# Small experts of a two-layer mixture computed in windows of 32 slots, their result mixed into rows expert by expert, and a weight ring of thirteen slots

## The chip, the cores and the metric

The kernel runs on one core of one Trainium2 chip, in one launch. The metric is the device time of that launch in microseconds (us), the median of three runs. All data are 32-bit floats. The engines are called PE (TensorE matmul), PEld (its weight loads), DVE (VectorE), ACT (ScalarE), POOL (GpSimd) and SP (SyncE, which issues the loads of weights).

## The reference, cut to what matters

The program is two blocks of two layers over 256 tokens of width 1024. Only the first block's mixture of small experts (`hier_moe`, once in each of its two layers) is touched. Each token goes to two of 32 experts, and its row is the weighted sum of their results:

```python
hg = silu(einsum('td,edf->tef', xt, w_gate)) * einsum('td,edf->tef', xt, w_up)   # f = 256
y  = y + einsum('tef,efd->td', hg * wg[..., None], w_down)                       # d = 1024
x  = layer_norm(DN_ALPHA * x + y, ln2_g[layer], ln2_b[layer])
```

There are 32 experts, each with a gate and an up matrix of 1024 x 256 and a down matrix of 256 x 1024, 1 MB each: 96 matrices in a layer. With the inputs drawn here, the most tokens that an expert gets is 25 in the first layer and 26 in the second (counted from the reference's routing on its own inputs).

## The kernel before, in words

**Routing and gathering.** The router picks experts. `sparse_experts` ranks the 512 (token, expert) pairs so that each expert owns a run of consecutive slots, and builds one-hot matrices `G` from tokens to slots. PE turns `G` (eight transposes, L2614) into `spread`, which is kept for the end, gathers the rows of the tokens into slot columns `e_xg` with two passes of 16 products (L2624), and after that idle products keep PE busy (L153). Then the experts start.

**One expert** (`SmallExperts`, W = 64): a window of 64 slot columns, copied by ACT from `e_xg` (L2118), is the stationary operand, and gate and up stream past it in 32 half-products a pass (L2010; the expert's two halves are called `first` and `second`). ACT applies silu (L2122), DVE multiplies (L2158), PE transposes the rows twice (L2031, `turn`), ACT copies, PE multiplies by down (L2041, `third`), ACT copies (L2125), PE transposes four times (L2050, `turn_out`) and DVE writes the slot columns `e_outT` (L2140). PE's order is: first(x+1), turn(x), turn_out(x-1), second(x+1), third(x). Where an expert has more than 64 tokens, another branch (`wide`) runs; here none does. ACT and DVE run a loop unrolled six times, PE is written out.

**After the last expert** all engines join, and `mix_slots` (then the last part of `sparse_experts`) transposes the slot columns back (L2768), weights each slot and splits it in a high and a low part (L2793, L2800), and multiplies by `spread` (L2777). Then DVE adds to the rows of `x` (L2806 in layer 1, L2808 in layer 2), and the norm follows. In layer 2 the first two weight tiles of the next mixer are split (ACT L135, DVE L139, from `meanwhile`) between the join and the mixing.

**Weights** come through a ring of nine 1 MB slots. For the small experts two of the three `weights_high` buffers are lent to it, which makes eleven. SP issues the loads strictly in order (L3595), each waiting until the tile that had its slot is marked used (`ring.used`). The order is gate 0, up 0, then gate(x+1), up(x+1), down(x). `second` marks two tiles used, `third` one. The two lent buffers come first in the order, and they are free only when the projection that ends the mixer (L160 to L162) is done; it uses four tiles of the ring and runs from the join after the mixer (about 92 us in layer 1).

Of the kernel before, what the change touches and what calls it, by code (L numbers as in the profile page):

```python
# [50 lines left out]
class WeightRing:  # L51
# [4 lines left out]
    def __init__(self, core):  # L56
        self.nc = core.nc
        self.buf, self.lows = core.sb_twice("weight_ring", [P, RING, SLOT])
        self.spare, self.highs = core.sb_twice("weights_high", [P, HIGHS, SLOT])
        self.full = [core.new_sem(f"weights_full_{i}") for i in range(RING + HIGHS)]  # L60
        self.used = core.new_sem("weights_used")
        self.high_ready, self.split_ready = core.new_sem("high_parts_ready"), core.new_sem("weights_split")
        self.loaded = [0] * (RING + HIGHS)
        self.place, self.last, self.before, self.target = {}, {}, {}, {}
        self.tiles = 0
        self.split_tiles = []
        self.plan = []

    def view(self, n, kt, cols):
        slot = self.place.get(n, n % RING)  # L70
        part = self.buf[:, slot, 0:kt * cols] if slot < RING else self.spare[:, slot - RING, 0:kt * cols]
        return part.rearrange("p (k n) -> p k n", k=kt)
# [6 lines left out]
    def lend_highs(self, p0, n):  # L79
# [3 lines left out]
        slots = extra + [(p0 + i) % RING for i in range(RING)]  # L83
        for slot in extra:
            self.last[slot] = self.split_tiles[-1]
        for i in range(n):
            slot = slots[i % len(slots)]
            self.place[p0 + i] = slot
            self.take_slot(p0 + i, slot)
# [1862 lines left out]
class SmallExperts:  # L1952

    W = 64

    def __init__(self, c, p0, n, unroll, xg, outT, tiles, landed, used, cnt, off):
        self.c, self.p0, self.n, self.unroll, self.xg, self.outT = c, p0, n, unroll, xg, outT
        self.gate_tile, self.down_tile = tiles
        self.landed, self.used, self.cnt, self.off = landed, used, cnt, off
        assert unroll % 2 == 0  # L1960
        self.x = c.S[:, 0, :, :].rearrange("p k t -> p (k t)")[:, 0:2 * KD * self.W].rearrange("p (b k s) -> p b k s", b=2, k=KD)
        self.wide_x = c.S[:, 1, :, :]
        flat = c.xT[:, :, :].rearrange("p k t -> p (k t)")
        self.out_rows = flat[:, 0:512]
        self.wide_hidden = flat[:, 1024:2048].rearrange("p (b m t) -> p b m t", b=2, m=2)
        spare = c.spare_x[:, :, :].rearrange("p k t -> p (k t)")
        self.hidden = spare[:, 0:2 * self.W].rearrange("p (m s) -> p m s", m=2)
        self.primed = spare[:, 640:642]
        self.squashed_rows, self.hidden_rows = spare[0:self.W, 1536:1792], spare[:, 1792:2048]
        self.wide_squashed = spare[:, 1024:1536].rearrange("p (m t) -> p m t", m=2)  # L1970
        self.windowed, self.squash_done, self.rows_ready = c.sig("small_window"), c.sig("small_squashed"), c.sig("small_hidden_rows")
        self.turned, self.hidden_ready = c.sig("small_turned"), c.sig("small_hidden")
        self.rows_copied, self.out_turned, self.written = c.sig("small_rows_copied"), c.sig("small_out_turned"), c.sig("small_written")
        self.wide_act, self.wide_dve = c.sig("wide_slots_act"), c.sig("wide_slots_dve")
        self.each = {self.windowed: 1, self.squash_done: 1, self.rows_ready: 1, self.turned: 1, self.hidden_ready: 1,
                     self.rows_copied: 1, self.out_turned: 1, self.written: 1, self.wide_act: 2, self.wide_dve: 2}
# [6 lines left out]
    def of(self, signal, x, i, part=None):  # L1983

        each = self.each[signal]
        return signal.sem, each * self.unroll * i + (self.base[signal] + each * x + (each if part is None else part))

    def load_count(self, eng, x, i):
        return eng.value_load(self.cnt[0:1, bass.ds(x + self.unroll * i, 1)], min_val=0, max_val=TOK)

    def by_width(self, eng, x, i, small, wide, count=None):

        if count is None:
            count = self.load_count(eng, x, i)
# [5 lines left out]
    def offset(self, eng, x, i):  # L2000
        return eng.value_load(self.off[0:1, bass.ds(x + self.unroll * i, 1)], min_val=0, max_val=SLOTS)

    def gate_and_up(self, x, k0, k1):
# [3 lines left out]
        gate, up = (self.c.ring.view(self.gate_tile(x) + a, KD, CH) for a in range(2))  # L2007
# [6 lines left out]
    def first(self, pe, x):  # L2014
        pe.wait_ge(*self.of(self.windowed, x, 0))
        if x >= 2:
            pe.wait_ge(*self.of(self.rows_ready, x - 2, 0))
# [4 lines left out]
    def second(self, pe, x):  # L2022
        self.gate_and_up(x, KD // 2, KD).then_inc(self.c.ring.used, 2)

    def turn(self, pe, x):
        pe.wait_ge(*self.of(self.rows_ready, x, 0))
        if x >= 2:
            pe.wait_ge(*self.of(self.hidden_ready, x - 2, 0))
        blocks = self.hidden_rows.rearrange("s (f m) -> s m f", m=2)
        for m in range(2):  # L2030
            last = self.c.nc.tensor.transpose(self.c.psum[:, 2 + x % 2, m * P:(m + 1) * P], blocks[:, m, :], self.c.ident[:, :])  # L2031
        last.then_inc(self.turned.sem, 1)

    def third(self, pe, x):
        nc, psum, W = self.c.nc, self.c.psum, self.W
        pe.wait_ge(*self.of(self.hidden_ready, x, 0))
        self.landed(pe, self.down_tile(x), 0)
        wt = self.c.ring.view(self.down_tile(x), 2, D)
        for m in range(2):
            for h in range(2):  # L2040
                last = nc.tensor.matmul(psum[h * W:(h + 1) * W, 4 + x % 2, :], self.hidden[:, m, :], wt[:, m, h * 512:(h + 1) * 512],  # L2041
                                        start=(m == 0), stop=(m == 1))
        last.then_inc(self.c.ring.used, 1)

    def turn_out(self, pe, x):
        pe.wait_ge(*self.of(self.rows_copied, x, 0))
        if x >= 2:
            pe.wait_ge(*self.of(self.written, x - 2, 0))
        for j in range(4):
            last = self.c.nc.tensor.transpose(self.c.psum[:, 6 + x % 2, j * P:(j + 1) * P], self.out_rows[:, j * P:(j + 1) * P], self.c.ident[:, :])  # L2050
        last.then_inc(self.out_turned.sem, 1)

    def wide_first(self, pe, x):
        nc, psum = self.c.nc, self.c.psum
        pe.wait_ge(*self.of(self.wide_act, x, 0, 1))
        pe.wait_ge(*self.of(self.wide_dve, x, 0, 1))
        for a, bank in ((0, 0), (1, 2)):
            wt = self.c.ring.view(self.gate_tile(x) + a, KD, CH)[:, :, :].rearrange("p k (f m) -> p k m f", m=2)
            for m in range(2):
                for k in range(KD):  # L2060
                    last = nc.tensor.matmul(psum[:, bank + x % 2, m * TOK:(m + 1) * TOK], wt[:, k, m, :], self.wide_x[:, k, :],
                                            start=(k == 0), stop=(k == KD - 1))
        last.then_inc(self.c.ring.used, 2)
        pe.wait_ge(*self.of(self.wide_dve, x, 0))

    def wide_third(self, pe, x):
        nc, psum = self.c.nc, self.c.psum
        if x >= 1:
            pe.wait_ge(*self.of(self.written, x - 1, 0))
        self.landed(pe, self.down_tile(x), 0)  # L2070
        wt = self.c.ring.view(self.down_tile(x), 2, D)
        for k in range(KD):
            for m in range(2):
                last = nc.tensor.matmul(psum[:, 4 + k // 2, (k % 2) * TOK:(k % 2 + 1) * TOK], wt[:, m, k * P:(k + 1) * P],
# [438 lines left out]

# [1288 lines left out]
```

## Time and profile before

| | us |
|---|---|
| median of 3 runs | 2313.65 (2313.26 to 2318.51) |
| the profiled execution, device time | 2317.6 |
| its span from first to last instruction | 2315.9 |
| PE busy | 2153.6 (93%) |
| DVE busy | 812.1 (35%) |
| ACT busy | 669.3 (29%) |

The 1.7 us between device time and span lie outside all instructions. All clock times below are microseconds from the start of that span. Layer 1's experts run from about 154 to 391, layer 2's from about 611 to 851. Each row of a timeline gives start, duration, engine, line, operation and tiles, and in brackets how long the engine was idle before and what it waited for. "issue" is a wait for nothing that the profile shows. A row of the stretches gives its bounds and length, then the busy time of PE, PEld, DVE, ACT and POOL with their instructions, the granted PE clock as a share of 2.4 GHz, the busy share of the DMA engines, and GB/s. A 32-bit product is recorded as two MATMUL rows with two LDWEIGHTS.

### The profile page before, as it was taken

How to read it: one execution, taken by the hardware profiler on the slowest of the kernel's cores; microseconds unless marked ns; L12 is line 12 of the kernel's file. 1: busy time of each engine (PE TensorE's matmuls, PEld its weight loads, DVE VectorE, ACT ScalarE, POOL GpSimd, SP SyncE). 2: the span in 40 equal slices, each digit the busy share in tenths (PEclk: the TensorE clock that was granted, in tenths of full speed). 3: DMA queues.
4: the chain of work that ended last, by engine and by line, in shares of the span. 5: the costliest groups of instructions: out<-in, count | busy, mean ns of one | idle time of the engine just before them, and what ended most of it. 6: DMA issues, size and time to landing. Idle time of an engine off the chain costs nothing.

```text
span 2315.9 us, 47748 instructions
## 1 busy us (share of the span) xinstructions
PE 2153.6 (93%) x19825; PEld 1642.6 (71%) x19825; DVE 812.1 (35%) x1483; ACT 669.3 (29%) x1151; POOL 70.3 (3%) x122
## 2 busy tenths in 40 slices
PE   7899898998998989898999998989999999999997
PEld 6675555977654559887999897876667676676775
DVE  5541112665411126974566688540000000000002
ACT  4422222463332234554333346420000000000002
POOL 0100000101000002000000200000000000000000
PEclk9999999998999999999999999999999999999999
DMA  6079999601799986333454642419999999999993
GB/s 233 22 279 418 418 419 346 169 1 34 313 420 418 419 315 176 115 128 127 146 182 152 190 164 87 145 38 330 391 371 393 378 378 399 369 377 398 369 386 123
DMA packets 196759, 610.08 MB, mean 263 GB/s; under 512 B 11472, under 2 KB 87072, under 8 KB 163728
## 3 DMA queue, kind: packets, MB, share of 16 engines
q1 hardware_dynamic: 190688, 590.84, 67.8%
q0 software_dynamic: 5248, 13.25, 2.5%
q8 instruction: 211, 3.46, 0.6%
q10 hardware_dynamic: 560, 2.10, 0.2%
q14 instruction: 52, 0.43, 0.1%
HBM read 605.11 MB, written 1.05 MB: 262 GB/s over the span
## 4 chain that ended last, share of the span: by engine, by line
PE 75%; DVE 11%; DMA 6%; ACT 3%; issue 3%; DVEq 1%; ACTq 0%; POOLq 0%
PE psum L2269 18%; PE psum L2274 12%; PE psum L2010 8%; PE psum L160 7%; PE psum L162 7%; PE psum L161 7%; DMA weight_ring<-in_moe_w_up_dram 6%; PE psum L2041 3%; DVE weight_ring_rounded L139 2%; PE psum L959 2%; ACT scores L993 1%; PE psum L2050 1%; PE psum L945 1%; PE psum L2777 1%; PE psum L2306 1%
## 5 line engine op out<-in xcount | busy, mean ns | idle before, releaser
L2269 PE MATMUL psum<-weight_ring,weights_high 128*32 128x512 f32 (+2 forms) x4608 | 478.1, 470 | 0.0
L2274 PE MATMUL psum<-weight_ring,weights_high 128*32 128x256 f32 (+1 forms) x2304 | 445.5, 346 | 0.0
L2274 PEld LDWEIGHTS psum<-weight_ring,weights_high 128*32 128x32 f32 x2304 | 242.7, 110 | 54.8 <-issue 1.0
L2010 PE MATMUL psum<-weight_ring,scores 128*64 128x256 f32 x1632 | 228.2, 395 | 39.8 <-issue 28.4
L2269 PEld LDWEIGHTS psum<-weight_ring,weights_high 128*32 128x32 f32 x4608 | 184.1, 110 | 85.1 <-issue 41.1
L2274 PE MATMUL psum<-weight_ring,xT_high 128*32 128x256 f32 x1056 | 232.2, 379 | 0.0
L2269 PE MATMUL psum<-weight_ring,xT_high 128*32 128x256 f32 (+1 forms) x2112 | 231.5, 486 | 0.0
L2010 PEld LDWEIGHTS psum<-weight_ring,scores 128*64 128x64 f32 x1632 | 130.4, 140 | 127.7 <-issue 88.8
L160 PE MATMUL psum<-xT_high_rounded,weights_high_rounded 128*128 128x256 f32 x768 | 216.8, 282 | 2.2 <-DVE xT_rounded L392 1.4
L162 PE MATMUL psum<-xT_high_rounded,weight_ring_rounded 128*128 128x256 f32 x768 | 216.2, 281 | 0.0
L2378 DVE TENSOR_TENSOR xT<-xT,psum 128x768 f32<-128x768 f32 (+1 forms) x24 | 21.8, 910 | 512.4 <-PE psum L2274 374.1
L161 PE MATMUL psum<-xT_rounded,weights_high_rounded 128*128 128x256 f32 x672 | 189.3, 282 | 0.0
L139 DVE TENSOR_TENSOR weight_ring_rounded<-weight_ring,weights_high_rounded 128x2048 fp32r<-128x2048 f32 (+3 forms) x76 | 159.7, 2113 | 65.6 <-ACT weights_high_rounded L135 65.0
L135 ACT ACTIVATE weights_high_rounded<-weight_ring 128x2048 fp32r<-128x2048 f32 (+3 forms) x76 | 133.4, 1767 | 48.5 <-PE psum L162 41.8
L160 PEld LDWEIGHTS psum<-xT_high_rounded,weights_high_rounded 128*128 128x128 f32 x768 | 144.6, 188 | 3.6 <-DVE xT_rounded L392 1.6
L2140 DVE COPY e_outT<-psum 128x512 f32 x64 | 44.3, 692 | 290.3 <-PE psum L2050 290.3
L162 PEld LDWEIGHTS psum<-xT_high_rounded,weight_ring_rounded 128*128 128x128 f32 x768 | 144.5, 188 | 0.0
L2274 PEld LDWEIGHTS psum<-weight_ring,xT_high 128*32 128x32 f32 x1056 | 114.8, 110 | 37.3
L2365 ACT ACTIVATE xT_high<-psum 128x768 f32<-128x768 f32 (+1 forms) x24 | 18.6, 776 | 414.9 <-PE psum L2306 414.9
L160 PE MATMUL psum<-weights_high_rounded,xT_high_rounded 128*128 128x512 f32 (+3 forms) x336 | 122.4, 364 | 14.5 <-DVE weight_ring_rounded L139 6.5
L161 PEld LDWEIGHTS psum<-xT_rounded,weights_high_rounded 128*128 128x128 f32 x672 | 126.5, 188 | 0.5
L161 PE MATMUL psum<-weight_ring_rounded,xT_high_rounded 128*128 128x512 f32 (+3 forms) x336 | 120.9, 360 | 0.0
(582 smaller groups left out, 3277.1 us busy)
## 6 DMA issues: line engine op xcount, KB each, us to landing
weight_ring<-in_moe_w_down_dram SPq DMA_DIRECT2D x142, 1024.0 KB, 9.1
weight_ring<-in_moe_w_up_dram SPq DMA_DIRECT2D x116, 1024.0 KB, 9.7
weight_ring<-in_moe_w_gate_dram SPq DMA_DIRECT2D x114, 1024.0 KB, 10.3
weight_ring<-in_moe_w_gate_dram SPq DMA_DIRECT2D x32, 768.0 KB, 6.5
weight_ring<-in_moe_w_up_dram SPq DMA_DIRECT2D x32, 768.0 KB, 4.5
weight_ring<-in_w_in_dram SPq DMA_DIRECT2D x20, 1024.0 KB, 8.5
weights_high<-in_moe_w_gate_dram SPq DMA_DIRECT2D x14, 1024.0 KB, 14.9
weights_high<-in_moe_w_up_dram SPq DMA_DIRECT2D x12, 1024.0 KB, 13.0
```

What stands on the lines that cost most here:

```text
L135: self.ring.nc.scalar.activation(self.high, self.whole, ACT.Copy).then_inc(self.ring.high_ready, 1)
L139: self.ring.nc.vector.tensor_tensor(self.low, self.whole, self.high.bitcast(F32), ALU.subtract).then_inc(self.ring.split_ready, 1)
L160: nc.tensor.matmul(out, lh, rh, start=start, stop=False)
L161: nc.tensor.matmul(out, lh, rl, start=False, stop=False)
L162: return nc.tensor.matmul(out, ll, rh, start=False, stop=stop)
L945: last = nc.tensor.transpose(c.psum[:, 4 + g % 2, a * P:(a + 1) * P], S[:, u % 4, place(i), s * P:(s + 1) * P], c.ident[:, :])
L959: last = nc.tensor.matmul(c.psum[:, 6 + u % 2, at:at + P], PT[g % PTS][:, a * P:(a + 1) * P], wide, start=(s == 0), stop=(s == kts[j] - 1))
L2010: last = self.c.nc.tensor.matmul(psum[at:at + W, x % 2, 0:CH], self.x[:, x % 2, k, :], w[:, k, :], start=(k == 0), stop=(k == k1 - 1), ski ...
L2041: last = nc.tensor.matmul(psum[h * W:(h + 1) * W, 4 + x % 2, :], self.hidden[:, m, :], wt[:, m, h * 512:(h + 1) * 512], start=(m == 0), st ...
L2140: nc.vector.tensor_copy(self.outT[:, :, bass.ds(o, W)].rearrange("p (h j) s -> p j h s", h=2), c.psum[:, 6 + y % 2, :].rearrange("p (j h s ...
L2269: last = nc.tensor.matmul(psum[32 * q:32 * q + 32, bank + c0 // 512, 0:c1 - c0], slots(q), w[:, c0:c1], start=start, stop=stop, skip_group ...
L2274: last = nc.tensor.matmul(psum[96:P, bank + c0 // 512, at:at + rest], slots(q, True), w[:, main:], start=start and at == 0, stop=stop, ski ...
```

## The change

For the small experts alone:

1. The window is 32 slots (W = 32). Gate and up are each split in two halves of the hidden columns, so that one product writes 32 partitions and 128 columns, and four of them stand side by side; down gives four blocks of 32 partitions and 256 columns. An expert of more than 32 tokens takes an additional arm (`wide`) after its small one, which does slots 0 to 255 anew with zeros in place of the first 32 slots' weights.
2. The result is mixed into the rows of all tokens at once: DVE builds a weighted one-hot matrix per expert (`choose`), PE transposes it with the hidden rows (three transposes), and `mix` adds 8 products an expert (32 rows deep, 128 x 256) into four PSUM banks that stay open over all experts. `turn_out`, the write of slot columns, the eight transposes of `G`, `sum_slots`, and `mix_slots` are gone for these layers.
3. The ring has thirteen slots: two new buffers (`e_more`, free from the join at the mixer's end on) come first, then the nine, then the two lent ones. The load order is gate, up, down of each expert in turn, and all three tiles are marked used together, after the down product and the branch (`release`).
4. ACT and DVE are written out for all 32 experts, where they had a loop. The large experts of the second block keep their way.

```diff
 class SmallExperts:
-    W = 64
+    W = 32
...
+        slots = own + [(p0 + i) % RING for i in range(RING)] + extra
...
         for k in range(k0, k1):
-            for w, at in ((up, 0), (gate, W)):
-                last = self.c.nc.tensor.matmul(psum[at:at + W, x % 2, 0:CH], self.x[:, x % 2, k, :], w[:, k, :],
+            for q, (w, m) in enumerate(((up, 0), (up, 1), (gate, 0), (gate, 1))):
+                last = self.c.nc.tensor.matmul(psum[q * W:(q + 1) * W, 4 + x % 2, 0:P], self.x[:, x % 2, k, :], w[:, k, m, :],
...
+    def mix(self, pe, x):
+        psum, W = self.c.psum, self.W
+        pe.wait_ge(*self.of(self.S_ready, x))
+        pe.wait_ge(*self.of(self.rows_copied, x))
+        for t in range(TT):
+            for h in range(4):
+                last = self.c.nc.tensor.matmul(psum[:, h, t * 256:(t + 1) * 256], self.S[h * W:(h + 1) * W, x % 2, t, :],
+                                               self.rows[h * W:(h + 1) * W, x % 2, :], start=(x == 0 and t == 0), stop=(x == self.n - 1),
+                                               skip_group_check=True)
...
+    def tensor(self, pe):
         for x in range(-1, self.n):
             if x + 1 < self.n:
                 self.first(pe, x + 1)
             if x >= 0:
                 self.turn(pe, x)
+            if x >= 2:
+                self.mix(pe, x - 1)
+            if x + 1 < self.n:
+                self.second(pe, x + 1)
+            if x >= 0:
+                self.down(pe, x)
+                if x == 0:
+                    self.mix(pe, 0)
+                self.by_width(pe, x, lambda: self.release(x), lambda: self.wide(pe, x))
+        self.mix(pe, self.n - 1)
...
+            if n in ring.begin:
+                sp.wait_ge(*ring.begin[n])
...
-                            pe.wait_ge(*taken)
                             idle_products(c, pe, 16, 4)
```

On PE, at the third expert of layer 1, one turn of the loop stood like this before (L2061 and L2074 are the branch that is not taken, TENSOR_LOAD reads the expert's count):

```order
L1989 TENSOR_LOAD e_cnt_i
L1989 ISA x2
L2010 MATMUL psum<-weight_ring,scores 64x256 [waits weights_full_3,weights_full_4,small_hidden_rows,small_window]
L2010 MATMUL psum<-weight_ring,scores 64x256 x7
L2031 MATMUL psum<-ident,xT_high 128x128 [waits small_hidden,small_hidden_rows]
L2031 MATMUL psum<-ident,xT_high 128x128
L2050 MATMUL psum<-ident,xT 128x128 [waits small_rows_copied]
L2050 MATMUL psum<-ident,xT 128x128 x3
L1995 COMPARE_AND_BRANCH
L2010 MATMUL psum<-weight_ring,scores 64x256 x8
```

And the same engine and place in the changed kernel (L2025 gate and up, L2047 and L2049 the three transposes, L2069 the mixing, L2059 down, L2078 the release):

```order
L2025 MATMUL psum<-weight_ring,scores 32x128 x15
L2047 MATMUL psum<-ident,xT_high 128x128 [waits experts_hidden,small_spread,small_chosen,experts_hidden_rows]
L2049 MATMUL psum<-ident,xT_high 128x128 x2
L2069 MATMUL psum<-xT,xT_high 128x256 [waits small_rows_copied,small_spread]
L2069 MATMUL psum<-xT,xT_high 128x256 x7
L2025 MATMUL psum<-weight_ring,scores 32x128 x16
L2059 MATMUL psum<-weight_ring,xT_high 32x256 [waits weights_full_3,experts_hidden]
L2059 MATMUL psum<-weight_ring,xT_high 32x256 x7
L2005 TENSOR_LOAD e_cnt_i
L2005 ISA x2
L2010 COMPARE_AND_BRANCH
L2078 MATMUL psum<-ones,ident 32x1 x2
```

The count is now read right before its one branch, the transposes of the output are gone, and the branch that is skipped holds 60 products.

On SP, the first loads behind the projection's four tiles of layer 1 stood like this before, all of them behind the two of `weights_high`:

```order
L3595 DMA weight_ring<-in_ab_w_o_dram 128x4x512 [waits weights_used] x4
L3595 DMA weights_high<-in_moe_w_gate_dram 128x2048 [waits weights_used]
L3595 DMA weights_high<-in_moe_w_up_dram 128x2048 [waits weights_used]
L3595 DMA weight_ring<-in_moe_w_gate_dram 128x2048 [waits weights_used]
L3595 DMA weight_ring<-in_moe_w_up_dram 128x2048 [waits weights_used]
```

In the changed kernel they wait first for the join at the mixer's end, and the lent buffers come last:

```order
L3638 DMA weight_ring<-in_ab_w_o_dram 128x4x512 [waits weights_used] x4
L3638 DMA e_more<-in_moe_w_gate_dram 128x2048 [waits stage_ended_without_pool]
L3638 DMA e_more<-in_moe_w_up_dram 128x2048 [waits stage_ended_without_pool]
L3638 DMA weight_ring<-in_moe_w_down_dram 128x2048 [waits weights_used]
L3638 DMA weight_ring<-in_moe_w_gate_dram 128x2048 [waits weights_used]
```

So seven loads stand ahead of everything that waits for the projection.

## Rows read from the trace of the kernel before

**Rows 1.** Stretches of layer 1: busy time of each engine, clock, DMA.
```profile
92.00:119.00 27.00, 24.84 (x105) 19.99 (x104) 9.58 (x9) 6.73 (x7) 8.63 (x12) 0.94 0.20 46
...
169.00:384.00 215.00, 192.70 (x1378) 108.22 (x1376) 33.17 (x60) 59.01 (x150) 0.00 (x0) 0.98 1.00 411
```

**Rows 2.** Loads as SP issues them: start, duration, tile.
```profile
119.16 0.34 SPq L3595 DMA_DIRECT2D weights_high<-in_moe_w_gate_dram  x1
...
157.75 0.33 SPq L3595 DMA_DIRECT2D weights_high<-in_moe_w_gate_dram  x1
...
168.76 0.33 SPq L3595 DMA_DIRECT2D weight_ring<-in_moe_w_down_dram  x1
...
360.99 0.80 SPq L3595 DMA_DIRECT2D weight_ring<-in_moe_w_down_dram  x2
...
625.45 0.33 SPq L3595 DMA_DIRECT2D weight_ring<-in_moe_w_down_dram  x1
...
817.47 0.81 SPq L3595 DMA_DIRECT2D weight_ring<-in_moe_w_down_dram  x2
```

**Rows 3.** Loads issued at 360.99, then 817.47: size, us from issue to landing.
```profile
weight_ring<-in_moe_w_down_dram SPq DMA_DIRECT2D x1, 1024.0 KB, 21.3
...
weight_ring<-in_moe_w_down_dram SPq DMA_DIRECT2D x1, 1024.0 KB, 21.5
```

**Rows 4.** The chain that ended last, around one expert of layer 1: start, us.
```profile
251.76 1.88 PE psum L2010 x16
...
253.65 1.94 PE psum L2041 x8
255.59 1.73 PE psum L2010 x16
257.32 0.44 PE psum L2031 x2
```

**Rows 5.** PE's timeline in layer 1, a gap of PE; ACT's, the window copy.
```profile
278.48 2.87 PE L2010 MATMUL psum<-weight_ring,scores 128*64 128x256 f32 x16 [3.31 <-issue]
...
253.05 0.64 ACT L2118 ACTIVATE scores<-e_xg 128x512 f32 x1 [1.41 <-issue]
```

**Rows 6.** The DMA queue of instructions, from 150 to 400 us.
```profile
q8 instruction: 39, 0.64, 1.0%
```

**Rows 7.** The chain at the end of layer 1's and layer 2's experts.
```profile
379.90 1.95 PE psum L2010 x16
...
390.23 0.67 PE psum L2050 x4
...
403.95 1.22 DVE x L2806
...
850.08 0.67 PE psum L2050 x4
...
853.05 2.43 DVE weight_ring_rounded L139 x2
...
866.26 1.22 DVE x L2808
```

**Rows 8.** The timeline between the router and layer 1's first expert.
```profile
141.59 1.09 PE L2614 MATMUL psum<-ident,weights_high_rounded 128*128 128x128 f32 x8 [0.79 <-DVEq L2586]
...
146.69 5.26 PE L2624 MATMUL psum<-weights_high_rounded,scores_rounded 128*128 128x512 f32 x20 [0.95 <-DVE probs_turned_rounded L2700]
...
154.03 3.67 PE L2010 MATMUL psum<-weights_high,scores 128*64 128x256 f32 x32
```

**Rows 9.** Products in narrow tiles elsewhere: four column tiles, two row tiles.
```profile
460.07 3.70 PE L1600 MATMUL psum<-weight_ring,c_blocks 128*32 128x128 f32 x128 [1.32 <-DVEq L1566]
...
482.39 2.00 PE L936 MATMUL psum<-c_kvT,c_qT 64*128 64x256 f32 x16 [1.03 <-POOLq L248]
```

**Rows 10.** Two small loads of POOL, at 131.6 and 869.8: size, us to landing.
```profile
gain<-in_ln_g_dram POOLq DMA_DIRECT2D x1, 512.0 KB, 8.9
...
cat<-in_norm_mix_w_dram POOLq DMA_DIRECT2D x1, 512.0 KB, 3.7
```

More of the change, by code:

```diff
@@ L70, in view @@
         slot = self.place.get(n, n % RING)
-        part = self.buf[:, slot, 0:kt * cols] if slot < RING else self.spare[:, slot - RING, 0:kt * cols]
+        if n in self.home:
+            part = self.home[n][:, 0:kt * cols]
+        else:
+            part = self.buf[:, slot, 0:kt * cols] if slot < RING else self.spare[:, slot - RING, 0:kt * cols]
         return part.rearrange("p (k n) -> p k n", k=kt)
@@ L77, in take_slot, with lend_highs @@
         self.last[slot] = n
-    def lend_highs(self, p0, n):
+    def lend_highs(self, p0, n, more, free):
         extra = [RING + (len(self.split_tiles) + a) % HIGHS for a in range(2)]
-        slots = extra + [(p0 + i) % RING for i in range(RING)]
+        own = [RING + HIGHS + a for a in range(2)]
+        slots = own + [(p0 + i) % RING for i in range(RING)] + extra
         for slot in extra:
@@ L88, in lend_highs @@
             self.place[p0 + i] = slot
+            if slot in own:
+                self.home[p0 + i] = more[:, slot - own[0], :]
+                if i < len(slots):
+                    self.begin[p0 + i] = free
             self.take_slot(p0 + i, slot)
@@ L2039, in third @@
         for m in range(2):
[L2040 to L2051, printed above, removed]
@@ new lines, in release, with wide @@
+    def release(self, x):
+        for sem, count in ((self.wide_pe.sem, self.each[self.wide_pe]), (self.c.ring.used, 3)):
+            self.c.nc.tensor.matmul(self.c.psum[0:self.W, 4 + x % 2, 256:257], self.c.ident[:, 0:self.W], self.c.ones[:, 0:1],
+                                    start=True, stop=True).then_inc(sem, count)
+    def wide(self, pe, x):
+        nc, psum = self.c.nc, self.c.psum
+        pe.wait_ge(*self.of(self.wide_act, x, 1))
+        pe.wait_ge(*self.of(self.wide_dve, x, 1))
+        pe.wait_ge(*self.of(self.S_ready, x))
+        pe.wait_ge(*self.of(self.rows_copied, x))
+        for a, bank in ((0, 4 + x % 2), (1, 6)):
@@ L2060, in wide_first @@
                 for k in range(KD):
[L2061 to L2070, printed above, removed]
-        wt = self.c.ring.view(self.down_tile(x), 2, D)
-        for k in range(KD):
-            for m in range(2):
-                last = nc.tensor.matmul(psum[:, 4 + k // 2, (k % 2) * TOK:(k % 2 + 1) * TOK], wt[:, m, k * P:(k + 1) * P],
-                                        self.wide_hidden[:, x % 2, m, :], start=(m == 0 and k % 2 == 0), stop=(m == 1), skip_group_check=True)
-        last.then_inc(self.c.ring.used, 1)
-        pe.wait_ge(*self.of(self.written, x, 0))
@@ L2081, in tensor @@
+        last.then_inc(self.c.ring.used, 3)
+    def tensor(self, pe):
         for x in range(-1, self.n):
-            count = following
-            if x == 0:
-                sum_slots(pe)
             if x + 1 < self.n:
-                following = self.load_count(pe, x + 1, 0)
                 self.first(pe, x + 1)
@@ L2166, in steps @@
-    def steps(self, eng, step, begin, end):
-        start = 2
-        turns = (self.n - 2 - start) // self.unroll
-        for x in range(begin, start):
-            step(eng, x, 0)
-        with eng.Fori(0, turns) as i:
-            for x in range(start, start + self.unroll):
-                step(eng, x, i)
-        for x in range(start + turns * self.unroll, end):
-            step(eng, x, 0)
-    def scalar(self, act, o):
-        self.steps(act, lambda eng, x, i: self.scalar_step(eng, x, i, o if x == -2 else None), -2, self.n)
@@ L3740, in stages @@
                         gain = cat[:, 0, :]
[L3741 removed]
+                        mixed = c.sig("chunk_added").now()
                         added = [c.sig("chunk_added").at(t + 1) for t in range(TT)]
```

704 lines of the change are left out of this document (372 added, 332 removed).

## The prediction, made before the changed kernel ran

> **What bounds the kernel now.** I read first the two stretches of small experts. From 169 to 384 us the DMA engines are busy all the time at 411 GB/s, and PE is busy 192.70 of 215.00 us [rows 1]; the arrival of weights sets the pace there. Then I looked at what starts and what ends that stream. SP issues the first expert load at 119.16, when the projection is done, though from 92 to 119 the DMA engines are busy for a fifth of the time only [rows 1, 2]. Eleven tiles fill the ring, two more go out at 157.75, and the 14th waits until 168.76 for the first expert's down product [rows 2]. From there the stream has no hole: the 95th tile is issued at 360.99 and lands 21.3 us later, at 382.3, and in layer 2 issue is at 817.47 and landing 21.5 us later, at 839.0 [rows 2, 3]. Counted from the 14th tile's issue (168.76 and 625.45) both give 213.5 us for 81 tiles, about 2.6 each. At the end, PE does the last 11.0 us of expert work from 379.90 to 390.90, and DVE's addition to `x` comes only at 403.95, since the slot columns are turned, split and mixed first; in layer 2 PE ends at 850.75 and the addition comes at 866.26 [rows 7].
>
> **What the change does, part by part.**
>
> *The way to the first expert.* The eight transposes of `G` go: with them the 0.85 us that they take, and the 0.95 us for which the gathering stands in its middle because DVE copies `spread` late [rows 8]. What is left are 32 products in two passes; 20 of them took 5.26 us [rows 8], 0.263 each, so from 141.6 all take 8.4 and end at 150.0 where they ended at 151.95. The first expert product starts 2.0 us earlier, at 152.0 where it was 154.03. The one-hot sums for positions and weights that DVE gains here lie beside the second pass. In layer 2 it is the same chain, so 2.0 us again.
>
> *One expert on PE.* Gate and up are 64 half-products of 128 columns in four column tiles. The nearest row is L1600, 128 of that very shape in 3.70 us, 0.029 each: 1.85 us where two times L2010 took 3.6 [rows 4, 9]. Down is 16 half-products of 256 columns in four tiles, 0.058 each by the same row, 0.9 us (L2041 took 1.7 to 1.9). The three transposes are six halves at 0.11 (L2031 took 0.44 for four, two rows of two), 0.65 us [rows 4]. The mixing has no row: 16 half-products of 256 columns in four row tiles of 32. With two row tiles side by side 16 took 2.00 us [rows 9], so four could give 1.0; one after another they would take 16 x 0.22 = 3.5. I take 1.3, as the row with two tiles shows that they do run side by side, and keep 0.9 and 3.5 as ends. The count is now read right before the branch, with the release behind it; a read with its branch costs ACT a gap of 1.41 us [rows 5], at best it hides behind the products queued. I take 1.2, ends 0.1 and 1.6. Sum: 1.85 + 0.9 + 0.65 + 1.3 + 1.2 = 5.9 us.
>
> *Gaps of PE.* In layer 1 PE stands still for about 3.3 us without a releaser once in six experts (five times, of which one row stands) [rows 5]; the queue of instructions moves 39 packets with 0.64 MB over these 32 experts [rows 6], so it goes with the length of the program. An expert was 26 products and 48 skipped, and is 53 and 60 skipped: a gap every 4 experts, 0.8 us each. Together 6.7 us an expert. Thirteen tiles lie ready at the start and the rest arrives as before, so PE has (385.1 - 152) / 32 = 7.28 us for each (385.1 is worked out below). It fits, with 0.58 to spare; ACT and DVE have under 4 us of work each. Arrival stays the bound.
>
> *When the stream starts.* The two new buffers and five ring slots are filled from 92 on and the rest by the projection's end. The ring is full long before 152, so what it saves is not bandwidth: it only makes 13 tiles of the 11. The 14th tile now waits for the first release. From 152.0: gate and up of expert 0 (1.85), half of 1 (0.93), the transposes (0.65), the other half (0.93), down (0.9), ACT's copy with its waits (0.5), mixing (1.3), branch and release (1.2), which ends at 160.3. So the 14th issue comes 8.5 us earlier in layer 1, and as much in layer 2 (617.0). The 95th tile, which is the last expert's up in the new order, lands 213.5 us later: 373.8 and 830.5.
>
> *The end.* From that landing PE has first(31) 0.93, turn 0.65, mix 1.3, second 0.93, down(30) 0.9, branch 1.2, turn(31) 0.65, mix 1.3, down(31) 0.9, branch 1.2, mix(31) 1.3: 11.3 us, to 385.1 and 841.8. The last down tile lands about 2.6 us after the up tile and is not waited for. Then all join, about 1.0 us, and DVE adds at 386.1 instead of 403.95: 17.8 us. In layer 2 the splits of the next two weight tiles, which lay before the mixing, remain between join and addition; from PE's end to the end of DVE's split were 4.7 us [rows 7]. 841.8 + 4.7 = 846.5 instead of 866.26: 19.8 us. Those tiles follow the experts' in the stream and need slots that experts 28 and 29 gave back.
>
> *What is given back.* PE now waits each time for weights, and after a gap of 3.31 us 16 half-products took 2.87 us where they take 1.88 [rows 4, 5]: the clock falls to half for some of it. I count 1.5 us per layer in the closing chain for this and for a gap of instructions that may fall there. After layer 2 a norm gain is loaded while weights still stream: 8.9 us beside a full stream, 3.7 us on idle engines [rows 10]; I count 1 us. The next mixers' weights land within about 20 us of the last expert tile and are first used some 20 us after the addition, so they are in time.
>
> *Sum.* 17.8 + 19.8 - 3.0 - 1.0 = 33.6 us. The profiled execution took 2317.6 (its span of 2315.9 and 1.7 around it, which stays), and that becomes 2284; it lies 4 us above the median of the runs, 2313.65, so I forecast **2280 us**.
>
> **Rivals.**
>
> *PE becomes the bound, a little.* If an expert costs PE 7.3 to 7.8 us in place of 6.7 (tile shapes change three times an expert, clock at half after each wait), the stage ends at 152 + 32 times that: at 7.5 it is 7 us later per layer, and the time 2294. Against it: where the clock is at half PE waits less and the clock comes back, and ten tiles wait in the ring meanwhile. For it: only 0.58 us to spare, on two estimates.
>
> *The mixing runs one after another (slower).* Then it costs 3.5 instead of 1.3, an expert costs 8.9, the addition comes at 152 + 32 x 8.9 + 1 = 438, 34 us later than before in each layer: about 2380. It decides from 7.84 us an expert on, where the stage ends as late as the old mixing. The two-tile row speaks against it [rows 9].
>
> *Every skipped branch costs a gap.* PE jumps over 60 products (240 instructions) an expert; before it jumped over 32 and 16, and the chain shows no gap at these [rows 4]. If the longer jump cost 3.3 us each time, an expert would take 5.9 + 3.3 = 9.2 and the time be about 2400.
> The Trainium skill ("Runtime: NRT & Kernel Launch", Instruction fetch mechanics) says that a taken branch whose target is outside the window already fetched has to wait for a fetch, and that blocks are 16 KiB; the 39 packets of 0.64 MB agree with the block. By that rule this rival would hold.
>
> *The step of two.* Gate and up are now read with every second column; no row has it. At half the speed an expert costs 1.85 more, 8.6, about 2360.
> The Trainium skill ("SBUF — State Buffer", the note on cachelines) holds a step of up to four 32-bit values to be free; no row here shows it.
>
> *The end is shorter.* With the branch hidden and mixing at 0.9, the closing chain has 11.3 - 2 x 1.1 - 3 x 0.4 = 7.9 us, and the first release comes 1.5 earlier: 10 us more gain, 2270.
>
> *It does nothing.* If something else held the addition (weights of the next mixer, the join with POOL), the time would stay near 2314; nothing in the chain points to it.
>
> **How the numbers follow.** Forecast 0.55 (its own range 2272 to 2288), shorter end 0.13, PE a little the bound 0.17, mixing in sequence 0.05, branch gaps 0.04, step of two 0.03, nothing 0.03. Down to 2265 the range takes in the shorter end (both layers at their best), up to 2302 most of the second case, and what lies beyond holds 0.2. A difference under 0.3% (7 us) can't be told from none: faster 0.85, same 0.04, slower 0.11.
>
> **What would show it.** In the changed trace: expert loads from 92 us on and all 13 landed by 130; the 14th issued near 160; gate and up at about 0.93 us a half; mixing near 1.3; the DMA share at 1.00 until about 375; layer 1's addition near 387, and 460 us from there to layer 2's. It is wrong if PE has no waits for weights late in a layer, if mixing takes over 2.5 us, or if "issue" gaps come with each expert.

## The result, and the profile after

The changed kernel takes **2401.48 us** (median of 4 runs, 2396.64 to 2407.93) where the kernel before takes 2315.76 (2313.26 to 2318.51): a ratio of 1.0372, 95% interval 1.0343 to 1.0401. I had forecast 2280. It is slower, by about the time that I had given to a rival with a chance of 0.04. The profiled execution has a span of 2399.2 us, 83.3 more than before.

Where they lie, from the first expert product, the last one and the addition to `x` of each layer (the column "no arm" is an experiment below):

| us | before | after | no arm |
|---|---|---|---|
| first expert of layer 1 | 154.0 | 152.4 | 152.4 |
| its 32 experts | 236.9 | 290.4 | 226.9 |
| from there to the addition | 13.1 | 0.3 | 0.3 |
| from it to layer 2's first expert | 206.8 | 201.6 | 203.5 |
| its 32 experts | 240.0 | 293.1 | 226.9 |
| from there to the addition | 15.5 | 3.8 | 3.8 |
| all that follows | 1449.6 | 1457.6 | 1455.4 |

The old mixing is gone as foreseen (about 12 us a layer), and each layer's experts take 53 us more. The stretches that answer to [rows 1], of the changed kernel:

```profile
92.00:119.00 27.00, 24.85 (x107) 20.08 (x106) 9.58 (x9) 7.18 (x7) 9.28 (x13) 0.94 0.96 347
169.00:384.00 215.00, 141.14 (x2365) 99.96 (x2366) 27.53 (x91) 31.73 (x114) 0.00 (x0) 0.84 0.88 340
```

The first row is as intended: from 92 on the DMA engines are busy for 0.96 of the time where it was 0.20. In the second they fall from 1.00 to 0.88 and from 411 to 340 GB/s, PE is busy for 141 of 215 us, and its granted clock is 0.84. So neither weights nor products fill this stretch. The landing of weights no longer appears among the waits of PE; in the same stretch they are:

```profile
PE psum L2025 <- issue: 68.9, 30, 6.1
PE psum L2069 <- issue: 6.9, 2, 3.9
PE psum L2049 <- issue: 2.2, 1, 2.2
```

(Total us, times, longest.) "issue" is a wait for nothing that the profile shows, the kind that was there once in six experts before [rows 5]. PE's timeline of the changed kernel, from the second expert's release on, with the gaps in brackets:

```profile
164.06 0.28 PE L2078 MATMUL psum<-ones,ident 128*32 128x1 f32 x4
170.40 1.94 PE L2025 MATMUL psum<-weight_ring,scores 128*32 128x128 f32 x32 [6.07 <-issue]
172.27 0.48 PE L2047 MATMUL psum<-ident,xT_high 128*128 128x128 f32 x1
172.54 0.63 PE L2049 MATMUL psum<-ident,xT_high 128*128 128x128 f32 x2
173.10 1.99 PE L2069 MATMUL psum<-xT,xT_high 32*128 32x256 f32 x16
175.02 1.12 PE L2025 MATMUL psum<-weight_ring,scores 128*32 128x128 f32 x32
175.96 1.04 PE L2059 MATMUL psum<-weight_ring,xT_high 128*32 128x256 f32 x16
176.82 0.26 PE L2078 MATMUL psum<-ones,ident 128*32 128x1 f32 x4
...
189.56 1.13 PE L2069 MATMUL psum<-xT,xT_high 32*128 32x256 f32 x10
193.69 0.71 PE L2069 MATMUL psum<-xT,xT_high 32*128 32x256 f32 x6 [3.00 <-issue]
```

Two things are to be seen. After a gap the same 32 half-products take 1.94 us and later 1.12: the granted clock is at its lower level for a while, 0.50 (1.2 GHz) behind the gap of 6.07 us and 1.00 (2.4 GHz) five microseconds later:

```profile
170.40:172.30 1.90, 1.90 (x33) 1.52 (x33) 0.00 (x0) 0.00 (x0) 0.00 (x0) 0.50 1.02 431
175.00:176.80 1.80, 1.80 (x52) 1.44 (x49) 0.29 (x2) 0.27 (x1) 0.00 (x0) 1.00 0.79 323
```

And a gap does not need a branch in front of it: at 193.69 it stands in the middle of one `mix`, between its tenth and eleventh half-product. Of 32 gaps of 1 us or more in layer 1, 18 stand behind a release and the branch, and 14 inside straight code. All idle time of this kind is 95.1 us in layer 1 (18.7 before) and 92.8 in layer 2 (15.0 before). The queue of instructions, in layer 1's experts, answers to [rows 6]:

```profile
q8 instruction: 56, 0.92, 1.2%
```

It is 37 packets in the same 32 experts before (the 39 of [rows 6] are those of a longer stretch). A packet is 16.4 KB, so the program of PE comes in pieces of that size.

The trace also ties the gaps to these packets. In the gap inside the `mix`, from 190.69 to 193.69, one packet of this queue starts between 191.4 and 192.5, and from 186.2 to 191.4 and from 192.5 to 195.7 there is none:

```profile
q8 instruction: 1, 0.02, 5.5%
```

All 32 gaps of 1 us or more in layer 1 end in this way, 2.2 to 3.0 us after a packet of this queue began; a packet itself takes about 1.0 us.

### The profile page after: what moved, and what is told of

It reads as the page before. It is cut to its first block, busy times and chain, and to the rows that moved or that the text cites. A ratio compares the mean times of both kernels' runs of the same rounds, so it can differ in the third digit from the quotient of the medians.

```text
span 2399.2 us, 53786 instructions
## 1 busy us (share of the span) xinstructions
PE 2092.8 (87%) x23265; PEld 1655.4 (69%) x23265; DVE 806.3 (34%) x1592; ACT 619.9 (26%) x1132; POOL 70.2 (3%) x122
## 4 chain that ended last, share of the span: by engine, by line
PE 68%; issue 11%; DVE 10%; PEld 5%; ACT 3%; DVEq 1%; PEldq 1%; DMA 1%; ACTq 0%; POOLq 0%
PE psum L2277 18%; PE psum L2282 12%; PE psum L169 7%; PE psum L170 7%; PE psum L171 7%; PE psum L2025 4%; PEld psum L2025 3%; PE psum L2069 2%; DVE weight_ring_rounded L148 2%; PE psum L968 1%; PEld psum L2069 1%; PE psum L2059 1%; PE psum L2695 1%; ACT scores L1002 1%; PE psum L653 1%
## 5 line engine op out<-in xcount | busy, mean ns | idle before, releaser
L2025 PE MATMUL psum<-weight_ring,scores 128*32 128x128 f32 x2816 | 133.6, 313 | 123.0 <-issue 122.3
L2025 PEld LDWEIGHTS psum<-weight_ring,scores 128*32 128x32 f32 x2816 | 97.6, 122 | 148.9 <-issue 147.6
L2069 PE MATMUL psum<-xT,xT_high 32*128 32x256 f32 x1024 | 112.4, 542 | 24.8 <-issue 23.1
L2192 DVE COPY xT_high<-psum 128x256 f32<-128x256 f32 x64 | 27.2, 425 | 293.6 <-ACT xT_high L2144 293.6
```

What stands on the lines that cost most here:

```text
L2025: last = self.c.nc.tensor.matmul(psum[q * W:(q + 1) * W, 4 + x % 2, 0:P], self.x[:, x % 2, k, :], w[:, k, m, :], start=(k == 0), stop=(k = ...
L2069: last = self.c.nc.tensor.matmul(psum[:, h, t * 256:(t + 1) * 256], self.S[h * W:(h + 1) * W, x % 2, t, :], self.rows[h * W:(h + 1) * W, x ...
L2192: nc.vector.tensor_copy(self.S[:, x % 2].rearrange("p t s -> p (t s)"), c.psum[:, 6, P:3 * P]).then_inc(self.S_ready.sem, 1)
```

## The experiments

The theory ("stream"): PE's instructions come piece by piece, the skipped arm's as well, and with 56 pieces a layer they come slower than PE could use them. Rivals: each jump costs a fetch, whatever its length ("jump"); the read of the count with its branch costs it ("any branch"); the new products themselves cost it ("work").

**Arm of PE taken out, and arms of 2, 30 and 120 products.** Nothing that is computed changes, since no arm ever runs. The first edit takes the arm out. The second gives it `count` products (0, 28 or 118) and the two of the release.

```diff
-                self.by_width(pe, x, lambda: self.release(x), lambda: self.wide(pe, x))
+                self.release(x)
...
+                self.by_width(pe, x, lambda: self.release(x), lambda: self.unused(pe, x, count))
```

> The changed kernel without its additional arm on PE: no read of the count and no branch, only the two release products; ACT and DVE keep their arms. No expert has over 32 tokens, so the result is the same. Theory 'stream': PE's instructions arrive in pieces of 16 KiB (256 instructions), skipped ones too, at about 5.1 us a piece while weights stream. An expert of the changed kernel is about 454 instructions, 1.77 pieces, 9.04 us, and that is its pace. Without the arm it is about 214, 0.84 pieces, 4.3 us: the arrival of weights is the bound again, the time 2275 to 2290. Theory 'jump': each jump to a place not yet fetched costs some 3.3 us, however long; the same 2275 to 2290 here. Rival 'work': the products of the new form and a clock at half set the pace; the time stays within 10 us of 2401.

> The changed kernel, count read and branch kept, but the arm that is skipped holds 2 products (8 instructions) in place of 60; the arm never runs. Stream: 222 instructions an expert, 0.87 pieces, so 2275 to 2290. Jump: the target lies in what is fetched already, 2275 to 2295. Rival 'any branch': the read of the count and the branch themselves empty PE's queue and cost the 2 to 3 us; then it stays near 2390 to 2400.

> The changed kernel with an arm of 30 products that is skipped (120 instructions); it never runs. Stream: 334 instructions, 1.30 pieces, 6.7 us an expert, below the 7.28 that the arrival of weights allows: 2280 to 2300. Jump: about half of the jumps end in another piece, 5.9 + 1.6 = 7.5 us an expert: 2290 to 2310. Any branch: 2390 to 2400.

> The changed kernel with an arm of 120 products that is skipped (480 instructions); it never runs. Stream: 694 instructions, 2.71 pieces at 5.1 us are 13.8 us an expert, 4.8 more than the changed kernel: about 2705, and the instruction queue moves some 60 packets more in the two layers. Jump: a single jump past nearly two pieces costs one fetch as before, so 2395 to 2430, with about as many packets as the changed kernel.

Measured, with packets of the instruction queue and idle time without a releaser counted over layer 1's experts:

| skipped products | packets | idle, us | us an expert | median, us | ratio to before |
|---|---|---|---|---|---|
| no arm, no branch | 26 | 0.9 | 7.09 | 2274.2 | 0.9832 (0.9816 to 0.9849) |
| 2 | 28 | 1.9 | 7.18 | 2277.2 | 0.9847 (0.9830 to 0.9863) |
| 30 | 42 | 62.3 | 7.57 | 2311.15 | 0.9990 (0.9975 to 1.0004) |
| 60 (the change) | 56 | 95.1 | 9.07 | 2401.48 | 1.0372 (1.0343 to 1.0401) |
| 120 | 82 | 158.4 | 12.08 | 2596.24 | 1.1224 (1.1206 to 1.1243) |

With two products in the arm, count and branch stay, and the time is that without them: 0.9 and 1.9 us idle in a whole layer. "Any branch" falls. From 60 to 120 products each layer-1 expert takes 3.0 us more, where "jump" allowed 0.5 at most; it falls too. The packets follow the skipped code: over the program 187, 190, 218, 247 and 302. From 2 to 60 products it is 57 packets or 0.94 MB for 2 x 32 x 58 x 4 = 14,848 more instructions, 63 bytes each, so one packet is about 260. "Stream" was right in kind, and its sizes were off both ways: 30 products cost 11 us more than its upper end, 120 cost 109 us less than its figure. I had taken 5.1 us for every piece; from 56 to 82 packets a piece adds (386.6 - 290.4) / 26 = 3.7 us, and only at 120 products, with the fetching hardly hidden, a packet comes every 386.6 / 82 = 4.7 us. PE's timeline with 120 skipped products has a gap after nearly every jump and one more inside the code:

```profile
269.39 0.90 PE L2025 MATMUL psum<-weight_ring,scores 128*32 128x128 f32 x23 [3.02 <-issue]
275.55 0.80 PE L2025 MATMUL psum<-weight_ring,scores 128*32 128x128 f32 x9 [5.26 <-issue]
...
285.16 0.35 PE L2025 MATMUL psum<-weights_high,scores 128*32 128x128 f32 x2 [2.68 <-issue]
...
296.19 1.93 PE L2025 MATMUL psum<-e_more,scores 128*32 128x128 f32 x32 [3.74 <-issue]
```

From no arm to the change, PE's idle time without a releaser in layer 1's experts grows by 94.2 us, its busy time by 26.0 (167.8 to 193.8, the same products at a granted clock of 0.85 where it was 0.91), and the 57.0 us of waits for weights go: together the 63 us that these experts take more. So what the skipped products cost is gaps and the clock after them, less the waits that they cover.

Without an arm the same stretch is what I had forecast for the change; PE waits for weights, at 407 GB/s:

```profile
169.00:384.00 215.00, 156.29 (x2939) 115.87 (x2930) 38.20 (x116) 40.47 (x142) 0.00 (x0) 0.90 1.00 407
```

PE's timeline of the same kernel, one expert between two waits for a landing:

```profile
279.31 1.12 PE L2025 MATMUL psum<-weight_ring,scores 128*32 128x128 f32 x32 [2.73 <-DMA weight_ring<-in_moe_w_up_dram]
...
286.75 1.12 PE L2025 MATMUL psum<-weight_ring,scores 128*32 128x128 f32 x32 [1.24 <-DMA weight_ring<-in_moe_w_up_dram]
287.81 0.33 PE L2047 MATMUL psum<-ident,xT_high 128*128 128x128 f32 x1
287.97 0.38 PE L2049 MATMUL psum<-ident,xT_high 128*128 128x128 f32 x2
288.29 1.15 PE L2069 MATMUL psum<-xT,xT_high 32*128 32x256 f32 x16
289.36 1.13 PE L2025 MATMUL psum<-weight_ring,scores 128*32 128x128 f32 x32
290.30 1.05 PE L2059 MATMUL psum<-weight_ring,xT_high 128*32 128x256 f32 x16
```

**Is it the skipping?** About as many instructions as with 30 skipped products (40 packets in layer 1's experts for 42), but all of them run:

```diff
-                self.by_width(pe, x, lambda: self.release(x), lambda: self.unused(pe, x, 28))
+                self.unused(pe, x, 28)
```

> The kernel with 30 skipped products, but without count and branch: 28 products of one column are executed behind each expert's down product, and the two of the release after them. As many instructions of PE as with 30 skipped ones (42 packets in a layer's experts), all of them run; what the 28 add to PE's work is 28 x 2 halves at about 0.03 us, 1.7 us an expert, on top of 5.3. Theory 'time': fetching goes on while instructions run, so the added work takes the place of gaps; about 7.1 us an expert, as much as the arrival of weights allows, idle time without a releaser under 25 us a layer where it is 64 to 69 with the skipped arm, 2276 to 2300. Theory 'bytes': each piece costs its share whatever runs beside it; the gaps stay and the work comes on top, 9.2 us an expert, about 2400.

2309.53 us, ratio 0.9982 (0.9965 to 0.9998), against 2311.15 with the same code skipped: an expert takes 7.68 us. The idle time fell from 62.3 to 22.3 us in layer 1 and the 28 products' 1.9 us an expert (L2084) came in its place, as "time" said; its total was 9 us too low, because 22 us stayed idle where PE now has nothing to spare. So a skipped instruction is not dearer than one that runs. It brings no time in which the next piece can come. And gaps do not need a jump: here there is none in front of them. The gaps stand in straight code alone (L2084 are the added products):

```profile
271.12 1.01 PE L2025 MATMUL psum<-weight_ring,scores 128*32 128x128 f32 x27 [0.63 <-issue]
...
272.74 1.88 PE L2084 MATMUL psum<-ones,ident 128*32 128x1 f32 x55
...
277.26 0.43 PE L2025 MATMUL psum<-weights_high,scores 128*32 128x128 f32 x2 [1.79 <-issue]
```

**The kernel before, with more and with less skipped code.** First the one, then the other:

```diff
     def wide_first(self, pe, x):
+        for q in range(60):
+            nc.tensor.matmul(psum[0:self.W, 7, 0:1], self.c.ident[:, 0:self.W], self.c.ones[:, 0:1], start=True, stop=True)
```
```diff
-                self.by_width(pe, x + 1, 0, lambda: self.second(pe, x + 1), lambda: self.wide_first(pe, x + 1), following)
+                self.second(pe, x + 1)
...
-                self.by_width(pe, x, 0, lambda: self.third(pe, x), lambda: self.wide_third(pe, x), count)
+                self.third(pe, x)
```

> The kernel before, with 60 products of one column added to its first skipped arm on PE (wide_first), which never runs: 108 skipped products an expert instead of 48, all else as it was. Stream: about 296 instructions become 536, 2.09 pieces. At 4.4 to 4.7 us a piece that is 9.8 us an expert, with 3.2 us for each further skipped piece 10.3, where 7.28 is the pace of arrival: 2460 to 2520. If skipped code costs nothing by itself (the fault lies in the new products, their number or tile shape): within 10 us of 2314.

> The kernel before without its two skipped arms on PE, with no counts read and no branches there; the result is the same, since no expert has over 64 tokens. Its 48 skipped products make 0.75 of 1.16 pieces an expert, at 4.4 to 4.7 us a piece 5.3 us against 7.28 of arrival: they are hidden, and the gaps of 3.3 us go but only the ones near the end count. So 2308 to 2316. If skipped pieces cost 3.2 us each whatever stands beside them, PE's pace before would have been above 7.28 and this kernel would be faster by more than 10 us.

With 60 more: 2513.22 us, ratio 1.0853 (1.0825 to 1.0882); 67 packets and 345.1 us for layer 1's experts, 3.6 us for each of the 30 packets more. The old products, without mixing or narrow tiles, become slow in the same way, so the new products are not the cause. PE there, an expert's down product and gate and up product with their gaps:

```profile
258.46 3.55 PE L2010 MATMUL psum<-weight_ring,scores 128*64 128x256 f32 x16 [3.85 <-issue]
...
277.23 3.68 PE L2041 MATMUL psum<-weights_high,xT_high 128*64 128x512 f32 x8 [4.73 <-issue]
```

Without any: 2299.99 us, ratio 0.9947 (0.9928 to 0.9967), 8 us below the range expected. The kernel before already paid for its arms, though the stretch of [rows 1] was full. Its 18.7 us idle are gone, the 14th tile goes out at 165.47 instead of 168.76, and the 81 tiles after it are issued in 189.1 us instead of 192.2; layer 1's addition comes 7.6 us earlier. The granted clock of the stretch is 1.00 where it was 0.98 [rows 1]:

```profile
169.00:384.00 215.00, 191.96 (x1382) 107.14 (x1382) 34.31 (x62) 59.69 (x151) 0.00 (x0) 1.00 1.02 415
```

**Do weights slow the fetch?** The changed kernel, with a quarter of each load from the sixth expert on; three quarters of these tiles are left out, so the sums are of other numbers:

```diff
+            if part > 1:
+                dst, src = (dst[:, 0:kt // part], src[:, 0:kt // part]) if kt >= part else (dst[:, :, 0:cols // part], src[:, :, 0:cols // part])
```

> The changed kernel with its arm of 60 products, but from the sixth small expert of each layer on every load brings a quarter of its tile only (in memory there stands what was loaded before, so the sums are of other numbers); waits, products and order stay. Theory 'shared': an instruction piece waits behind weights on the same DMA engines, which makes it 4.7 us (386.6 us for 82 packets of the instruction queue in layer 1 of the kernel with 120 skipped products). With a quarter of the bytes the piece comes in under 3 us, PE's own work of 6 to 6.5 us an expert is the bound, and each layer ends some 70 us earlier than in the changed kernel: 2250 to 2290. Theory 'fixed': the piece costs the same without weights beside it; 9.0 us an expert, 2385 to 2405.

2311.37 us, ratio 0.9995 (0.9979 to 1.0012), between the two: both theories missed. Layer 1's experts take 240.0 us in place of 290.4, with 56 packets in both, and the idle time goes from 95.1 to 62.6.

```profile
169.00:384.00 215.00, 157.97 (x2971) 113.60 (x2962) 34.81 (x114) 39.97 (x144) 0.00 (x0) 0.91 0.35 106
```

So the weights on the same DMA engines lengthen the fetching, and do not explain it alone: at 106 GB/s two thirds of the idle time are still there. What they lengthen lies, as far as the trace goes, ahead of the packet: from its start to the end of the gap it is 2.4 to 3.0 us here (19 gaps from 180 us on) and 2.2 to 3.0 in the changed kernel, and a packet takes about 1.0 us in both; but from one packet's start to the next one's it is 4.2 us here and 5.5 there (medians).

**A version that keeps the arms.** PE's experts are written twice in each layer, and one count, the largest, chooses. The edit with the path without arms last; the other has the two exchanged:

```diff
+            with pe.If(most >= way.W + 1):
+                way.tensor(pe, True)
+            with pe.Else():
+                way.tensor(pe, False)
```

> The changed kernel with PE's experts written twice in each layer: DVE takes the largest count, PE reads it once, and where it is at most 32 PE runs the experts without arms, otherwise the same experts with their arms as in the changed kernel. The path without arms stands first, so its end jumps over the other (some 14,500 instructions) before the join. Stream and jump: like the kernel without an arm, 2274, plus one fetch of 3 to 5 us a layer for the long jump: 2277 to 2287. If the long skipped path is fetched through, it costs 57 pieces, over 180 us a layer.

> As the two paths before, but the path with arms stands first and the one without last, so the long jump lies ahead of the first expert. There the ring is full and the stream waits for the first expert's release, so a fetch of 3 to 5 us delays it as much: 2277 to 2287 too; hidden behind the copies of the gathered rows it would be 2274 to 2278.

2282.58 us, ratio 0.9859 (0.9836 to 0.9882), with the path without arms first, and 2279.46, 0.9849 (0.9828 to 0.9869), with it last. With 190 and 192 packets over the program the long unused path isn't fetched through. The long jump costs about what was said. With the short path first, DVE's addition waits in layer 1 (idle time in brackets; it is 3.21 without an arm), 4.6 us after PE's last product in place of 0.3:

```profile
384.90 2.35 DVE L2857 SCALAR_TENSOR_TENSOR x<-x,psum 128x1024 f32<-128x1024 f32 x2 [7.48 <-POOLq L257]
```

With it last, the 14th tile goes out at 162.85 where it is 159.82 without an arm.

Then the release is made earlier in the short path (the first line stands in `second`, for gate and up, the other in `down`), and the load order is the old one again; the two were not tried apart:

```diff
+            last.then_inc(self.c.ring.used, 2)
...
+            last.then_inc(self.c.ring.used, 1)
```

> As the two paths with the one without arms last, and there the tiles are given back early: gate and up after the expert's last product with them, down after its own, with the load order of the kernel before (gate and up of the next expert ahead of down). The first two tiles come free at about 157 where the first release stood at 162.9 us, so the stream of weights starts 5 to 6 us earlier in each layer. If the arrival of weights is the bound from there on, the time is 2266 to 2274. If PE itself holds the pace or the end, it stays at 2277 to 2284.

**2263.42 us**, ratio 0.9782 (0.9765 to 0.9800), the fastest of all, and 3 us below the range. SP's first issue behind the ring is at 156.90 (162.85 with the late release):

```profile
156.90 0.33 SPq L3655 DMA_DIRECT2D e_more<-in_moe_w_down_dram  x1
```

DVE's addition of layer 1 comes at 378.52 (384.22 with the late release):

```profile
378.52 2.35 DVE L2864 SCALAR_TENSOR_TENSOR x<-x,psum 128x1024 f32<-128x1024 f32 x2 [3.30 <-POOLq L257]
```

**The ring alone**, taken back to eleven slots in the kernel without an arm:

```diff
-        slots = own + [(p0 + i) % RING for i in range(RING)] + extra
+        slots = extra + [(p0 + i) % RING for i in range(RING)]
```

> The changed kernel without an arm on PE (2274) and with the ring of eleven slots, filled from the projection's end on as before; the new load order and the late release stay. The two further slots hold two tiles at 2.6 us each when the stream starts again, 5.2 us a layer: 2282 to 2287. If the earlier filling matters as well (eleven tiles from 119 on not landed in time), 2288 or more; if neither matters, 2274.

2282.29 us, ratio 0.9860 (0.9839 to 0.9880), 8 above the kernel with thirteen: the two slots are worth somewhat less than the two tiles a layer that they hold (10 us at 2.6 us a tile).

## Why the prediction was wrong

**The step that failed is "Gaps of PE".** I took 0.8 us an expert, one gap in four experts, by scaling the gaps of before with the length of the program. It is 3.0 us of gaps (95.1 / 32). PE's own work is 5.3 us (226.9 us without an arm, less 57.0 of waits for weights, by 32), and 6.1 with the clock at its lower level after gaps (193.8 / 32); with the gaps that is 9.07. The scaling was wrong because fetching had been hidden behind work: before, an expert had 26 products on which PE was busy for 6.7 us (213.6 / 32), and 1.16 pieces to be fetched (37 / 32). The change cut the work to 5.3 us and raised the pieces to 1.75. Both moves eat the same cover, and past it every piece costs 3.5 to 3.7 us of stage time. With the measured gaps in their place my own sum gives 5.9 + 3.0 = 8.9 us, above the 7.84 that I had worked out as the point of no gain.

**The rival "every skipped branch costs a gap"** gave 9.2 us and 2400; measured were 9.07 and 2401. Its size was right by luck, as its mechanism is not what happened: a branch over two products costs 0.1 us, one over 120 costs more than one over 60, and of the 32 gaps only 18 stand at a branch. I had set it at 0.04 because the chain showed no gap at the branches before. That row could not speak: there the piece had time to come. The rows that could were the gaps without a releaser [rows 5], 18.7 us in layer 1, which I saw as rare, and the packets [rows 6].
The Trainium skill ("Runtime: NRT & Kernel Launch", Instruction fetch mechanics) has PE's stream fetched ahead in order, in 16 KiB blocks, and mostly hidden, with a wait at a taken branch that leaves the fetched window. The size and the order agree with the 16.4 KB a packet and with packets for the skipped code; "mostly hidden" holds without an arm (0.9 us idle in 227) and not at 56 packets in 290 us. Such a wait at a branch is seen at the long jump (4.6 us to the addition in place of 0.3). It is not what the gaps of the change consist of: 14 of the 32 stand in straight code, and with 28 executed products and no branch 22.3 us of gaps are left.

**Point by point, the rest.**

- *First expert:* 152.0 forecast, 152.45 measured; the gathering took 8.22 us for 8.4. Kernels that differ only behind this point have it at 150.2 to 152.5, so the half microsecond says nothing.
- *Products:* two halves of gate and up at 1.06 and 0.94 (1.85 forecast together), down 0.86 (0.9), mixing 1.07 (1.3), from start to start in the kernel without an arm. Four row tiles run side by side, and gate and up with the step of two are 0.15 us over the forecast, not 1.85; so both rivals fall. Read and branch: 0.1 us an expert where I took 1.2; the lower end was right.
- *The 14th issue:* 160.3 forecast, 159.87 in the changed kernel:

```profile
159.87 0.33 SPq L3638 DMA_DIRECT2D e_more<-in_moe_w_up_dram  x1
```

- *Stream and end* never came about in the change, as PE set the pace. Without an arm they did: the last awaited tile lands at 370.1 (373.8 forecast) and the closing chain is 9.2 us in place of 11.3, as in the rival "the end is shorter", so the addition comes at 379.65 (386.1). That the kernel without an arm takes 2274 is near my 2280 partly because errors cancel: a better end of the experts, a worse stretch behind them.
- *Given back:* I counted 1 us for the norm gain's load after layer 2. It takes 6.8 us instead of 3.7 [rows 10], now lies on the chain that ended last, and what follows the addition is 7.9 us longer (5.8 without an arm). This step missed as well; how much of it is that load and how much the products behind it was not tried apart.

```profile
cat<-in_norm_mix_w_dram POOLq DMA_DIRECT2D x1, 512.0 KB, 6.8
```

What would have shown me wrong I had named: "issue" gaps with each expert, and no waits for weights. Both came.

## What to carry to other kernels

Count the instructions of the busiest engine in a stage, skipped ones too, and divide the time by the pieces: here 26 to 28 pieces in 227 to 230 us were free, 37 in 237 already cost some us, and past 42 each further piece of about 260 instructions cost 3.5 to 3.7 us. Making the work of a stage shorter and its code longer at the same time uses up the same cover twice. A fallback that practically never runs belongs behind one decision for the whole stage, which here cost 5 to 8 us in place of 127 and, with the early release, made the change a gain of 2.2%.

## What the runs showed of the hardware that was not expected

- Skipped code is fetched: 57 packets more for 14,848 skipped instructions. A path of some 14,500 instructions that is jumped as a whole is not (192 packets against 187 without it).
- A gap of PE for lack of instructions ends 2.2 to 3.0 us after a packet of 16.4 KB began, in all 32 gaps of 1 us or more in layer 1 of the changed kernel, though the packet takes 1.0 us.
- With the arms of the kernel before taken out (12 packets in place of 37 in a layer's experts) the stream of weights itself was faster: from the 21st tile's landing to the 93rd's it is 180.5 and 180.8 us in the two layers, where it was 184.7 and 183.4. That it is the instruction traffic that slows the weights is argued from this, not shown apart.
- What stays open is what one fetch consists of ahead of its packet: with a quarter of the weights beside it the idle time went from 95.1 to 62.6 us, and nothing here shows what the rest is.
